# A nineteenth weight slot for the first expert round, in a tile whose tables are loaded again later

## The chip, the cores and the metric

The kernel runs on one core of one Trainium2 chip. The metric is the device time of one execution in microseconds (us), lower is better. Weights are float32 and come from the chip's memory (HBM) by DMA into on-chip memory (SBUF). Almost every weight transfer is one megabyte (1024 KB, "a matrix" below), asked for by SyncE (the queue SPq in the profile).

## The reference, cut to what matters

Two transformer blocks on 256 tokens of width 1024. The first ends in a hierarchical mixture of experts; the second is a block with neighbourhood attention, and its rotary embedding and window mask come from constant tables.

```python
def hierarchical_moe(h, w_rg, b_rg, w_re, b_re, w1, w3, w2):   # h: 256 x 1024
    g_logits = h @ w_rg + b_rg                 # 8 groups, one is chosen for each token
    e_logits = (h @ w_re + b_re).reshape(T, 8, 8)
    ...                                        # two of the group's 8 experts per token
    out = (silu(x @ w1[e]) * (x @ w3[e])) @ w2[e]     # 1024 -> 256 -> 1024, weighted and added

def second_block(x, c, ctx, ...):
    ...
    q = _apply_rope(_heads(parts[4]), cos, sin)
    k = _apply_rope(_heads(parts[5]), cos, sin)
    ...
    attn = _neighbourhood_attention(q, k, v, k_c, v_c, rpb[i])
```

## The kernel before

**Stages.** The kernel is one program with an instruction list written by hand for each engine and semaphores between them. Stage A (lines 637 to 643 on SyncE) streams the weights of the first block, `fills` 0 to NA-1, through a ring of eight one-megabyte slots: a slot is asked for again when the product that reads it is done. Then come the experts, and then the second block, whose fills NA and up go through the same eight slots (lines 697 to 704).

**Experts.** Tokens are sorted by group and cut into rounds of 64 slots; a round runs all eight experts of one group on its 64 tokens. Each round reads 24 matrices, j = 0 to 23 in `moe_order`: four "up" matrices (w1 and w3 of two experts) for pair 0, four for pair 1, two "down" matrices (w2) for pair 0 (j = 8, 9), four up for pair 2, two down (14, 15), four up for pair 3 (16 to 19), two down for pair 2 (20, 21) and two for pair 3 (22, 23). TensorE reads them in that order (`up`, line 1098, and `down`, line 1139), and each adds to the semaphore `moe_used`. Round 0 is group 0 for certain, so its weights are asked for before the router has spoken; from round 1 on, SyncE waits for `table` (line 680) and reads the group from a register. In rounds 1 to 4 TensorE also makes six products for the second block's context (lines 1106 to 1113), each with one matrix of its own (`context_dma`, line 678).

**Slots.** In all rounds matrices go through twelve slots in turn (`MRING = 12`): four "beside" the ring and the ring's eight. Matrix j of round 2 or later takes slot j % 12 and may be asked for once the matrix twelve earlier has been used (`used_before`, line 564). In rounds 0 and 1 six more slots are at hand, because their memory is not yet wanted for something else (`EXTRA = {0: 12, 1: 6}`, line 518): they take matrices 12 to 17 of round 0 and then 6 to 11 of round 1. So 18 matrices are on the chip or on their way before the first is used. `VC`, one of the six (number 2), takes 14 of round 0 and 8 of round 1.

**Requests before the first round.** SyncE asks in the order of line 656: 4, 5, 0 to 3, 12 to 17, then 6 to 11, which go into the ring's slots as the last products of stage A free them. Matrix 10 follows the context product `kc`, matrix 11 the product `pp` (line 756 in the profile); between the two TensorE runs the five small rank products (lines 1054 to 1058) that end in `rank_ps`. Then 18 to 23 follow `moe_used`, then round 1.

**Tables and small tensors.** `CST` holds all constant columns: 512 in a first load (line 633; ident, ustrict, ones) and 1331 in a second (line 641, behind fill 1: cosT, sinT, winmask, of 1024 columns together, and small ones). `QKN`, `ONB` and `RW` (norm gains and router weights) are tiles of their own, loaded by ScalarE's queue. `ustrict` and `RW` are last read by the router and rank products just ahead of the experts, `QKN` and `ONB` earlier. cosT and sinT are first read by VectorE at lines 2370 and 2373, winmask by GpSimd at line 1800, all in the second block.

Of the kernel before, what the change touches and what calls it, by code (L numbers as in the profile page):

```python
# [61 lines left out]
BY_COLUMNS = np.arange(T).reshape(T // GW, GW // 8, 8).transpose(1, 0, 2).reshape(-1)  # L62
NEAR = P + 32
CONST_COLS, _at = {}, 0
for _name, _n in (("ident", 128), ("ustrict", 128), ("ones", 256), ("cosT", 256), ("sinT", 256),
                  ("winmask", 2 * T), ("invfreq", 16), ("iota_slot", 128), ("rev8", 8), ("pick16", 16), ("row0", 128), ("round_id", ROUNDS)):
    CONST_COLS[_name] = (_at, _n)
    _at += _n
NCONST = _at

FIRST = CONST_COLS["cosT"][0]


def constants():

    c = np.zeros((P, NCONST), np.float32)

    def put(name, value):
        a, n = CONST_COLS[name]
        c[:, a:a + n] = value  # L80

    i = np.arange(P)
    put("ident", np.eye(P))
    put("ustrict", i[:, None] < i[None, :])
    put("ones", 1.0)

    half = HD // 2
    inv = 10000.0 ** (-np.arange(0, half, 2, dtype=np.float32) / np.float32(half))
    t = BY_COLUMNS
    d = np.arange(P) % HD  # L90
    where = np.where(d[:, None] < 32, (t // GW)[None, :], (t % GW)[None, :]).astype(np.float32)
    ang = where * inv.astype(np.float32)[d % 16][:, None]
    put("cosT", np.cos(ang.astype(np.float64)))

    put("sinT", np.sin(ang.astype(np.float64)) * np.where(i % 32 < 16, -1.0, 1.0)[:, None])
    col = BY_COLUMNS % GW
    for tile in range(2):
        qc, kc = col[tile * P:tile * P + P], col
        start = np.clip(qc - WIN // 2, 0, GW - WIN)
        inside = (kc[None, :] >= start[:, None]) & (kc[None, :] < start[:, None] + WIN)  # L100
        at = CONST_COLS["winmask"][0] + tile * T
        c[:, at:at + T] = np.where(inside, 0.0, -1e30)
    put("invfreq", 10000.0 ** (-np.arange(16, dtype=np.float32) / np.float32(16)))
    put("iota_slot", np.arange(P) % SLOT)
    put("rev8", 8 - np.arange(8))
    put("pick16", i[:, None] % 32 == np.arange(16)[None, :])
    put("row0", (i % 32 == 0)[:, None])
    put("round_id", np.arange(ROUNDS))
    m = np.zeros((P, 6, P), np.float32)
    s, t2 = i[:, None], i[None, :]  # L110
    m[:, 0] = s // 64 == t2 // 64
    m[:, 1] = s // 32 == t2 // 32
    m[:, 2] = s // 16 == t2 // 16
    m[:, 3] = s // 8 == t2 // 8
    m[:, 4] = (s // 8 == t2 // 8) & (s > t2)
    m[:, 5] = s == t2
    return c, m


def build(nc, a, out):  # L120
    with ExitStack() as ctx:
# [14 lines left out]
        CST = sb("CST", [P, NCONST])  # L136
        MSK = sb("MSK", [P, 6, P], U8)
        VEC = sb("VEC", [P, NVEC])
        QKN = sb("QKN", [P, 2, QK])
        ONB = sb("ONB", [P, GK])  # L140
        RB = sb("RB", [P, 72])
        RW = sb("RW", [P, DK, 72])
        LNM = sb("LNM", [P, DK])
        PG = sb("PG", [P, D])
        POSI = sb("POSI", [P, TT], I32)
        SM = sb("SM", [P, 1200])
# [30 lines left out]

        def const(name):
            at, n = CONST_COLS[name]
            return CST[:, at:at + n]  # L180

        def vec(name, k=0, n=1):
# [333 lines left out]

        MRING = 12
        beside = area(M0 - 2048, 6, 2048)
        EXTRA = {0: 12, 1: 6}
        extra_pairs = [beside[:, 4:6, :], None, AR[:, 0:4096].rearrange("p (w n) -> p w n", w=2)]  # L520
        extra_single = [VC.rearrange("p t c -> p (t c)"), area(5120, 2048)]

        def extra_at(j, r):

            if isinstance(r, int) and r in EXTRA and 0 <= j - EXTRA[r] < 6:
                return j - EXTRA[r]
            return None

        def ring_at(j, r):

            if isinstance(r, int) and r < 2:
                turns = [(q, i) for q in range(2) for i in range(NM) if extra_at(i, q) is None]
                n = turns.index((r, j))
                return n % MRING, 16 * (n // MRING + 1)
            return j % MRING, r * 32 + 16 * (j // MRING)
# [11 lines left out]

        def expert_slot(j, r):
            x = extra_at(j, r)
            if x in (2, 3):  # L550
                return extra_single[x - 2]
            return expert_pair(j - j % 2, r)[:, j % 2, :]

        def arrived(j, r):

            x = extra_at(j, r)
            if x is None:
                m, n = ring_at(j, r)
                return f"arr_m{m}", n
            if x in (2, 3):  # L560
                return f"arr_x{x}", 16 * (r + 1)
            return f"arr_x{x - x % 2}", 32 * (r + 1)

        def used_before(j, r):

            if not (isinstance(r, int) and r < 2):
                return r * NM + (j - MRING + 1)
            x = extra_at(j, r)
            if x is not None:
                return EXTRA[0] + x + 1 if r else None  # L570
            turns = [(q, i) for q in range(2) for i in range(NM) if extra_at(i, q) is None]
            n = turns.index((r, j))
            if n < MRING:
                return None
            q, i = turns[n - MRING]
            return q * NM + i + 1
# [4 lines left out]
        SET = 5  # L581


        CTX_SLOT = [extra_single[1], extra_pairs[0][:, 0, :]]

        def ctx_slot(n):
            return CTX_SLOT[n % 2].rearrange("p (k n) -> p k n", k=DK)
# [12 lines left out]
            _, k, n = fills[f]  # L600
            return ring[:, slot_of(f), 0:k * n].rearrange("p (k n) -> p k n", k=k)

        EARLY, SMALL = 16, 16 * 12

        NORMS = ["x", "lat", "ctx", "qk", "o", "hm", "ple", "two", "y"]
        NORMED = [n for n in NORMS if n not in ("x", "hm", "ple", "y")]
# [18 lines left out]
        def _(sp):  # L625

            for half in range(2):
                ks = slice(4 * half, 4 * half + 4)
                sp.dma_start(XT[:, ks, :], a["xT"][:, ks, :]).then_inc(S(f"x_in{half}"), 16)
                sp.dma_start(slot_view(0)[:, ks, :], fills[0][0][:, ks, :])\  # L630
                  .then_inc(S("second_half" if half else f"arr_a{slot_of(0)}"), 16)
            sp.dma_start(X, a["x"][0].rearrange("(t p) d -> p t d", p=P)).then_inc(S("xrow_in"), 16)
            sp.dma_start(CST[:, 0:FIRST], a["consts"][:, 0:FIRST]).then_inc(S("early_in"), 16)

            def stream_a():
                for f in range(1, NA):
                    if f >= RING:
                        sp.wait_ge(S("res_a"), last_result[f - RING] + 1)
                    sp.dma_start(slot_view(f), fills[f][0]).then_inc(S(f"arr_a{slot_of(f)}"), 16)
                    if f == 1:  # L640
                        sp.dma_start(CST[:, FIRST:NCONST], a["consts"][:, FIRST:NCONST]).then_inc(S("small_in"), 16)

            stream_a()

# [8 lines left out]
                    src = a[name][0, bass.ds(g * EPG + e, 1), :, :].rearrange("o (p k) n -> p (o k) n", p=P)  # L653
                    sp.dma_start(dst.rearrange("p (k n) -> p k n", k=DK), src).then_inc(there, 16)

            for j in (4, 5, 0, 1, 2, 3, 12, 13, 14, 15, 16, 17, 6, 7, 8, 9, 10, 11):
                if MRING - RING <= j < MRING:
                    f = NA - MRING + j
                    sp.wait_ge(S("res_a"), last_result[f] + 1)
                    if f in summed_until:  # L660
                        sp.wait_ge(S("seven_dve"), summed_until[f])
                else:
                    sp.wait_ge(S("merged"), 4)
                if j == 16:

                    sp.wait_ge(S("seven_dve"), step("out", "C21"))
                expert_dma(j, 0, 0)
            for j in range(18, NM):
                sp.wait_ge(S("moe_used"), used_before(j, 0))
                expert_dma(j, 0, 0)  # L670

            def context_dma(n):

                if n < 2:
                    sp.wait_ge(S("moe_used"), NM + EXTRA[1] + (3, 0)[n] + 1)
                else:
                    sp.wait_ge(S("ctx_ps"), n - 1)
                sp.dma_start(ctx_slot(n), CTX[n][0][0]).then_inc(S(ctx_arrived(n)[0]), 16)
# [2 lines left out]
            ctx_behind = {(1, 23): 0, (2, 15): 1, (2, 23): 2, (3, 15): 3, (3, 23): 4, (4, 22): 5}  # L681
            for r in range(1, SET):
                g = sp.value_load(RT[0:1, r + 1:r + 2], min_val=0, max_val=NG - 1)
                for j in range(NM):
                    sp.wait_ge(S("moe_used"), used_before(j, r))
                    expert_dma(j, r, g)
                    if (r, j) in ctx_behind:
# [9 lines left out]
            for f in range(NA, NA + NC_):  # L697
# [4 lines left out]
                if f - RING in summed_until:  # L702
                    sp.wait_ge(S("seven_dve"), summed_until[f - RING])
                sp.dma_start(slot_view(f), fills[f][0]).then_inc(S(f"arr_a{slot_of(f)}"), 16)

            sp.wait_ge(S("na_nmax"), H2 * TT)
            for g in range(GW // 8):
# [15 lines left out]
        def _(pe):  # L723
# [110 lines left out]

            for ks in (range(4), range(4, 8)):
                if ks[0]:
                    pe.wait_ge(S("second_half"), 16)
                for part in range(2):
                    product(of["cq"][0], XT, parts=(part,), ks=ks,
                            ahead=(lambda k: pe.wait_ge(S("hT_dve" if k < 4 else "hT_act"), k % 4 + 1)) if part == 0 else None)  # L840
# [209 lines left out]
            product(of["kc"][0], HT, parts=(1,))  # L1050

            pe.wait_ge(S("group"), 1)
            U, ONE = const("ustrict"), const("ones")[:, 0:P]
            pe.matmul(B[5][:, 0:8], U, GOH[:, 0, :], start=True, stop=True)
            pe.matmul(B[5][:, 8:16], ONE, GOH[:, 0, :], start=True, stop=False)
            pe.matmul(B[5][:, 8:16], U, GOH[:, 1, :], start=False, stop=True)
# [647 lines left out]
        def _(pool):  # L1704
# [87 lines left out]
                return BM[:, n % 4].rearrange("p (b k) -> p b k", b=4)[:, 0:4:3, :]  # L1792

            nc.gpsimd.memset(BM[:, :, P:P + T], 0.0)
            for n in range(4):
                bias_dma(n)
            for n in range(H2 * TT):
# [12 lines left out]
        def _(dve):  # L1810
# [551 lines left out]
            for m in range(8):  # L2362
# [3 lines left out]
                i = (of["q2"] + of["k2"])[m]  # L2366
                dve.wait_ge(S("emptied_act"), emptied[i][1])
                d3 = dst.rearrange("p (a t) -> p a t", a=2)
                link(V_.stream_shuffle(dst, RAW[:, m % 2, :], [(lane + 16) % 32 for lane in range(32)]))
                V_.tensor_tensor(d3, d3, over(const("sinT").unsqueeze(1), 2, T), ALU.mult)  # L2370
                raw = RAW[:, m % 2, :].rearrange("p (a t) -> p a t", a=2)
# [176 lines left out]
```

## Time and profile before

| | us |
|---|---|
| three runs | 1199.32, 1198.98, 1202.13 (median 1199.32) |
| the profiled execution | 1198.61 |
| its span, first to last instruction | 1196.8 |
| TensorE busy | 1144.1 (96%) |
| VectorE, ScalarE, GpSimd busy | 508.1, 238.4, 113.5 |
| transferred | 325.75 MB, mean 272 GB/s |

The span leaves 1.8 us of the execution outside. Times in the profile run from the span's start. The chain that ended last goes back from the last instruction to what released each step: TensorE holds 84% of it, DMA 8%, VectorE 3%. The busy share of TensorE is a mean over stages with different limits; the transfers run at full rate only in a part of the span. A request's time to landing runs from its issue on SyncE to its last byte's semaphore.

### The profile page before, as it was taken

Reading aid. Unit: us, or ns where it says so; the run is one execution under the profiler, and the core shown is the slowest. Engines: PE = TensorE matmul, PEld = TensorE weight load, DVE = VectorE, ACT = ScalarE, POOL = GpSimd, SP = SyncE. Lnnn points to the kernel's source line nnn. Section 1 sums busy time; section 2 is a strip of 40 time slices with the busy share of each in tenths; the row PEclk is TensorE's granted clock in tenths of the full one; section 3 lists DMA queues with packets and bytes.
Section 4 is the critical chain, followed back from the end, with each engine's and each line's share of the span. In section 5 each row is a group of like instructions: output and inputs, shape, how many; then the busy total and the mean of one; then the engine's idle time right before and its main releaser. Section 6 shows DMA issues by size and latency. Waiting matters only on the chain.

```text
span 1196.8 us, 13043 instructions
## 1 busy us (share of the span) xinstructions
PE 1144.1 (96%) x5136; PEld 655.7 (55%) x5136; DVE 508.1 (42%) x850; ACT 238.4 (20%) x455; POOL 113.5 (9%) x116
## 2 busy tenths in 40 slices
PE   7999999999999999999989889899999999999995
PEld 6877888857434454544433333354448844457642
DVE  2246547474121202011202020476755666666676
ACT  3222664103000001010100000122001011058611
POOL 0016334000000000000000000000000020046300
PEclk9999999999999999999989999999999999999998
DMA  9999323287999999999999999954455454462310
GB/s 315 364 301 342 108 106 100 82 340 296 382 421 414 408 408 420 415 414 420 415 421 422 421 423 421 362 186 140 141 176 194 159 180 154 140 215 94 111 22 35
DMA packets 117334, 325.75 MB, mean 272 GB/s; under 512 B 8992, under 2 KB 62368, under 8 KB 92704
## 3 DMA queue, kind: packets, MB, share of 16 engines
q1 hardware_dynamic: 111464, 317.24, 70.1%
q0 software_dynamic: 1536, 4.20, 1.1%
q10 hardware_dynamic: 4280, 3.57, 0.9%
q8 instruction: 37, 0.61, 0.2%
q14 instruction: 17, 0.14, 0.0%
HBM read 322.89 MB, written 1.05 MB: 271 GB/s over the span
## 4 chain that ended last, share of the span: by engine, by line
PE 84%; DMA 8%; DVE 3%; ACT 2%; issue 1%; SPq 1%; POOL 1%; DVEq 0%; POOLq 0%; ACTq 0%
PE bank L774 23%; PE bank L1098 16%; PE bank L753 16%; PE bank L1139 7%; DMA AR<-in_w 7%; PE bank L756 4%; PE bank L1074 2%; PE bank L1110 2%; PE bank L1113 2%; PE bank L1262 1%; PE bank L1282 1%; PE bank L1250 1%; PE bank L1177 1%; DMA ring<-in_w_in 1%; PE bank L1125 1%
## 5 line engine op out<-in xcount | busy, mean ns | idle before, releaser
L753 PE MATMUL bank<-HT,ring 128*128 128x256 f32 x864 | 192.8, 381 | 0.7 <-DMA ring<-in_w_in 0.7
L1098 PE MATMUL bank<-ring,AR 128*64 128x512 f32 x608 | 173.9, 612 | 14.5 <-DMA AR<-in_w 10.1
L753 PEld LDWEIGHTS bank<-HT,ring 128*128 128x128 f32 x864 | 162.7, 190 | 28.5 <-issue 6.5
L2261 DVE TENSOR_TENSOR AR<-AR,bank 128x256 f32<-128x256 f32 x32 | 13.5, 421 | 273.5 <-ACT AR L1521 273.0
L1098 PE MATMUL bank<-AR 128*64 128x512 f32 x416 | 127.1, 609 | 0.7 <-DMA AR<-in_w 0.6
L774 PE MATMUL bank<-ring,AR 128*128 128x512 f32 x280 | 122.1, 594 | 3.0 <-DVE AR L1841 1.8
L1098 PEld LDWEIGHTS bank<-ring,AR 128*64 128x64 f32 x608 | 50.9, 140 | 106.0 <-issue 102.9
L774 PE MATMUL bank<-ring,HN 128*128 128x512 f32 x224 | 97.3, 592 | 0.0
L774 PEld LDWEIGHTS bank<-ring,AR 128*128 128x128 f32 x280 | 52.5, 190 | 68.4 <-issue 66.8
L1139 PE MATMUL bank<-ring,AR 128*64 128x512 f32 x352 | 79.6, 594 | 0.0
L1708 POOL TENSOR_TENSOR SM<-SM 128x2 f32<-128x2 f32 (+3 forms) x8 | 11.6, 1449 | 681.1 <-DVE SM L1823 641.4
L774 PE MATMUL bank<-ring,HT 128*128 128x512 f32 x168 | 73.7, 592 | 0.0
L774 PEld LDWEIGHTS bank<-ring,HN 128*128 128x128 f32 x224 | 42.6, 190 | 53.5 <-issue 53.3
L2276 DVE TENSOR_TENSOR HN<-HN,bank 128x512 f32<-128x512 f32 x32 | 31.1, 1039 | 84.8 <-PE bank L1177 84.8
L1098 PEld LDWEIGHTS bank<-AR 128*64 128x64 f32 x416 | 38.3, 139 | 40.5 <-issue 40.1
L1528 ACT ACTIVATE AR<-bank 128x256 f32<-128x256 f32 x32 | 12.3, 383 | 208.2 <-PE bank L1125 208.2
L774 PEld LDWEIGHTS bank<-ring,HT 128*128 128x128 f32 x168 | 31.7, 190 | 38.3 <-issue 38.0
L1139 PEld LDWEIGHTS bank<-ring,AR 128*64 128x64 f32 x352 | 24.6, 137 | 47.1 <-issue 43.2
L1521 ACT ACTIVATE AR<-bank 128x256 f32<-128x256 f32 x32 | 12.3, 383 | 144.5 <-PE bank L1098 144.5
L1872 DVE TENSOR_TENSOR ring<-ring 128x2048 f32<-128x2048 f32 x12 | 28.0, 2331 | 23.6 <-PE bank L774 23.6
L756 PE MATMUL bank<-ring,AR 128*128 128x256 f32 (+1 forms) x136 | 29.6, 377 | 7.6 <-DMA ring<-in_w_in 7.3
L1139 PE MATMUL bank<-AR 128*64 128x512 f32 x160 | 36.3, 593 | 0.0
(362 smaller groups left out, 1369.6 us busy)
## 6 DMA issues: line engine op xcount, KB each, us to landing
ring<-in_w SPq DMA_DIRECT2D x120, 1024.0 KB, 16.7
AR<-in_w SPq DMA_DIRECT2D x72, 1024.0 KB, 14.8
ring<-in_w_in SPq DMA_DIRECT2D x60, 1024.0 KB, 7.3
ring<-in_w_mod SPq DMA_DIRECT2D x12, 1024.0 KB, 10.0
AR<-in_w_in SPq DMA_DIRECT2D x6, 1024.0 KB, 17.8
ring<-in_w_out SPq DMA_DIRECT2D x4, 1024.0 KB, 5.0
ring<-in_w_ple_gate SPq DMA_DIRECT2D x4, 1024.0 KB, 10.7
AR<-in_bias POOLq DMA_DIRECT2D x32, 128.0 KB, 2.6
```

The costliest lines, as they stand in the source:

```text
L753: mm = pe.matmul(bank[:, part * T:part * T + T], w[:, k, c0 + part * P:c0 + part * P + P], act[:, k, :], start=(k == 0), stop=(k == k_n - 1))
L756: mm = pe.matmul(bank[:, part * 256:part * 256 + n], act[:, k, part * P:part * P + P], w[:, k, c0:c0 + n], start=(k == 0), stop=(k == k_n ...
L774: mm = pe.matmul(bank[:, :], stationary(k), slot_view(f)[:, k, :], start=(k == 0), stop=(k == 3))
L1074: mm = pe.matmul(B[0][:, k * SLOT:k * SLOT + SLOT], HN[:, t, k * P:k * P + P], SELR[:, t, :], start=(t == 0), stop=(t == TT - 1))
L1098: mm = pe.matmul(bank[e * SLOT:e * SLOT + SLOT, :].rearrange("p (w n) -> p w n", w=2), XG[:, k, :], w, start=(k == 0), stop=(k == DK - 1))
L1110: mm = pe.matmul(bank[:, part * T:part * T + T], w[:, k, part * P:part * P + P], HT[:, k, :], start=(k == 0), stop=(k == DK - 1))
L1113: mm = pe.matmul(bank[:, part * 256:part * 256 + 256], HT[:, k, part * P:part * P + P], w[:, k, :], start=(k == 0), stop=(k == DK - 1))
L1139: mm = pe.matmul(B[5][half * SLOT:half * SLOT + SLOT, :], HHT[:, p % 2, c, e * SLOT:e * SLOT + SLOT], w[:, c, half * 512:half * 512 + 512] ...
L1521: nc.scalar.activation(SGM[:, p % 2], B[3 + p % 2][:, 0:FE], ACT.Sigmoid).then_inc(S("moe_sig"), 1)
L1872: V_.tensor_tensor(w22, w22, w11, ALU.subtract).then_inc(S("seven_dve"), 1)
L2261: V_.tensor_tensor(SGM[:, p % 2], SGM[:, p % 2], bank[:, 0:FE], ALU.mult).then_inc(S("moe_silu"), 1)
L2276: ins = V_.tensor_tensor(hn, hn, B[SCATTER[2 * t + half]][:, :].rearrange("p (q k) -> p q k", k=DK), ALU.add)
```

## The change

A tile `LATE` of 2048 columns (one matrix) takes in cosT, sinT, winmask (columns 0 to 1023), ustrict (1024 to 1151), RW, QKN and ONB. At the start only the last four are loaded; the first three, 512 KB, are loaded behind the experts, behind fill NA+7. In between, the whole tile is slot number 6 of the extra ones and holds matrix 20 of round 0, asked for between 10 and 11, once `rank_ps` says that ustrict has been read. The memory used is the same. In round 1, matrix 8 no longer uses `VC`: it takes the next turn of the twelve slots, and is asked for ahead of matrix 0 of its round, so that 36 turns remain in rounds 0 and 1. SyncE's list of requests has one more small transfer at the start (ustrict, 64 KB) and one later (512 KB); the second table load shrinks from 1331 to 307 columns and the first from 512 to 384. VectorE and GpSimd wait for the late load before they read the tables.

```diff
+for _name, _n in (("ident", 128), ("ones", 256), ("invfreq", 16), ("iota_slot", 128), ("rev8", 8), ("pick16", 16),
+                  ("row0", 128), ("round_id", ROUNDS),
+                  ("ustrict", 128), ("cosT", 256), ("sinT", 256), ("winmask", 2 * T)):
...
+FIRST, NCONST, NALL = CONST_COLS["invfreq"][0], CONST_COLS["ustrict"][0], _at
...
+        LATE = sb("LATE", [P, 2048])
+        NLATE = NALL - CONST_COLS["cosT"][0]
+        UST = LATE[:, NLATE:NLATE + P]
+        RW = LATE[:, 1152:1728].rearrange("p (k n) -> p k n", k=DK)
+        QKN = LATE[:, 1728:1728 + 2 * QK].rearrange("p (a b) -> p a b", a=2)
+        ONB = LATE[:, 1920:1920 + GK]
...
-        EXTRA = {0: 12, 1: 6}
+        EXTRA = {(0, 12): 0, (0, 13): 1, (0, 14): 2, (0, 15): 3, (0, 16): 4, (0, 17): 5, (0, 20): 6,
+                 (1, 6): 0, (1, 7): 1, (1, 9): 3, (1, 10): 4, (1, 11): 5}
+
+        ORDER = [list(range(NM)), [8] + [j for j in range(NM) if j != 8]]
...
-        extra_single = [VC.rearrange("p t c -> p (t c)"), area(5120, 2048)]
+        extra_single = {2: VC.rearrange("p t c -> p (t c)"), 3: area(5120, 2048), 6: LATE[:, :]}
...
-                turns = [(q, i) for q in range(2) for i in range(NM) if extra_at(i, q) is None]
+                turns = [(q, i) for q in range(2) for i in ORDER[q] if extra_at(i, q) is None]
...
                     if f == 1:
                         sp.dma_start(CST[:, FIRST:NCONST], a["consts"][:, FIRST:NCONST]).then_inc(S("small_in"), 16)
+                        sp.dma_start(UST, a["consts"][:, NCONST:NCONST + P]).then_inc(S("small_in"), 16)
...
-            for j in (4, 5, 0, 1, 2, 3, 12, 13, 14, 15, 16, 17, 6, 7, 8, 9, 10, 11):
+            for j in (4, 5, 0, 1, 2, 3, 12, 13, 14, 15, 16, 17, 6, 7, 8, 9, 10, 20, 11):
...
+                elif j == 20:
+
+                    sp.wait_ge(S("rank_ps"), 1)
...
-            for j in range(18, NM):
+            for j in (18, 19, 21, 22, 23):
...
-                for j in range(NM):
+                for j in ORDER[r] if r < 2 else range(NM):
...
                 sp.dma_start(slot_view(f), fills[f][0]).then_inc(S(f"arr_a{slot_of(f)}"), 16)
+                if f == NA + RING - 1:
+                    sp.dma_start(LATE[:, 0:NLATE], a["consts"][:, NALL - NLATE:NALL]).then_inc(S("early_in"), 16)
...
             nc.gpsimd.memset(BM[:, :, P:P + T], 0.0)
+            pool.wait_ge(S("early_in"), 32)
...
                 d3 = dst.rearrange("p (a t) -> p a t", a=2)
+                dve.wait_ge(S("early_in"), 32)
```

## Rows read from the trace of the kernel before

**Rows 1.** The page, 40 slices of the span (29.9 us each): GB/s transferred.

```profile
GB/s 315 364 301 342 108 106 100 82 340 296 382 421 414 408 408 420 415 414 420 415 421 422 421 423 421 362 186 140 141 176 194 159 180 154 140 215 94 111 22 35
```

**Rows 2.** Chain that ended last, in order of time: start us, us, what.

```profile
9.60 12.01 DMA ring<-in_w_in
21.66 27.89 PE bank L753 x128
...
538.14 11.39 DMA AR<-in_w
...
731.56 3.65 PE bank L1098 x16
```

**Rows 3.** TensorE's waits, 293 to 536 us: who for whom, total us, times, longest.

```profile
PE bank L1177 <- ACT AR L1535: 0.7, 1, 0.7
```

**Rows 4.** TensorE's waits, 536 to 790 us.

```profile
PE bank L1098 <- DMA AR<-in_w: 10.6, 5, 3.8
PE bank L1098 <- DMA ring<-in_w: 4.3, 3, 2.1
```

**Rows 5.** Timeline of SyncE's requests: start us, us, queue, line, xcount.

```profile
270.25 0.80 SPq L654 DMA_DIRECT2D AR<-in_w  x2
...
281.54 12.06 SPq L654 DMA_DIRECT2D ring<-in_w  x2
300.28 0.80 SPq L654 DMA_DIRECT2D AR<-in_w  x2
...
391.26 1.91 SPq L654 DMA_DIRECT2D ring<-in_w  x2
409.00 0.81 SPq L654 DMA_DIRECT2D AR<-in_w  x2
...
473.36 0.81 SPq L654 DMA_DIRECT2D AR<-in_w  x2
```

**Rows 6.** Busy time in stretches: us, PE, PEld, DVE, ACT, POOL, PEclk, DMA share, GB/s.

```profile
290.00:300.00 10.00, 10.00 (x54) 4.90 (x52) 0.77 (x2) 1.88 (x2) 0.00 (x0) 1.00 0.31 109
410.00:411.00 1.00, 1.00 (x8) 0.39 (x6) 0.96 (x3) 0.00 (x0) 0.00 (x0) 1.00 0.62 197
```

**Rows 7.** Landing of the request issued at 392.83 (matrix 11 of round 2).

```profile
DMA to landing us min/median/max: 18.7/18.7/18.7
```

**Rows 8.** Landing of the request issued at 409.00 (matrix 12 of round 2).

```profile
DMA to landing us min/median/max: 5.4/5.4/5.4
```

**Rows 9.** Landing of the request issued at 739.76 (last of the experts).

```profile
DMA to landing us min/median/max: 16.5/16.5/16.5
```

**Rows 10.** Landing of the request issued at 293.27 (matrix 11 of round 0).

```profile
DMA to landing us min/median/max: 4.8/4.8/4.8
```

**Rows 11.** Landing of the request issued at 300.28 (matrix 18 of round 0).

```profile
DMA to landing us min/median/max: 6.3/6.3/6.3
```

**Rows 12.** Landings of the requests issued at 250.01 and 270.25, in this order.

```profile
DMA to landing us min/median/max: 22.0/22.0/22.0
...
DMA to landing us min/median/max: 6.0/6.0/6.0
```

**Rows 13.** Landing of the request issued at 246.03 (first of a burst of eight).

```profile
DMA to landing us min/median/max: 7.5/7.5/7.5
```

**Rows 14.** Timeline of 18 to 22 us: HT on VectorE, and TensorE's first product that reads it.

```profile
18.83 2.48 DVE L1933 TENSOR_TENSOR HT<-AR,bank 128x512 f32<-128x512 f32 x4 [1.60 <-PE bank L845]
21.66 8.69 PE L753 MATMUL bank<-HT,ring 128*128 128x256 f32 x39 [0.69 <-DMA ring<-in_w_in]
```

**Rows 15.** SyncE around the late load; first readers of the tables (VectorE, GpSimd).

```profile
759.84 9.96 SPq L704 DMA_DIRECT2D ring<-in_w_in  x3
784.26 10.67 SPq L704 DMA_DIRECT2D ring<-in_w_in  x4
...
910.37 0.69 DVE L2370 TENSOR_TENSOR AR<-AR,CST 128x512 f32<-128x512 f32 x1
...
964.35 0.95 POOL L1794 MEMSET AR<- 128x1024 f32 x1 [163.70 <-DVE AR L2360]
```

More of the change, by code:

```diff
@@ L64 @@
 CONST_COLS, _at = {}, 0
-for _name, _n in (("ident", 128), ("ustrict", 128), ("ones", 256), ("cosT", 256), ("sinT", 256),
-                  ("winmask", 2 * T), ("invfreq", 16), ("iota_slot", 128), ("rev8", 8), ("pick16", 16), ("row0", 128), ("round_id", ROUNDS)):
+for _name, _n in (("ident", 128), ("ones", 256), ("invfreq", 16), ("iota_slot", 128), ("rev8", 8), ("pick16", 16),
+                  ("row0", 128), ("round_id", ROUNDS),
+                  ("ustrict", 128), ("cosT", 256), ("sinT", 256), ("winmask", 2 * T)):
     CONST_COLS[_name] = (_at, _n)
     _at += _n
-NCONST = _at
-FIRST = CONST_COLS["cosT"][0]
+FIRST, NCONST, NALL = CONST_COLS["invfreq"][0], CONST_COLS["ustrict"][0], _at
 def constants():
-    c = np.zeros((P, NCONST), np.float32)
+    c = np.zeros((P, NALL), np.float32)
     def put(name, value):
@@ L138, in build @@
         VEC = sb("VEC", [P, NVEC])
-        QKN = sb("QKN", [P, 2, QK])
-        ONB = sb("ONB", [P, GK])
         RB = sb("RB", [P, 72])
-        RW = sb("RW", [P, DK, 72])
         LNM = sb("LNM", [P, DK])
+        LATE = sb("LATE", [P, 2048])
[4 more added lines that the diff above has]
+        ONB = LATE[:, 1920:1920 + GK]
         PG = sb("PG", [P, D])
@@ L179, in const @@
             at, n = CONST_COLS[name]
+            if at > NCONST:
+                at -= CONST_COLS["cosT"][0]
+                return LATE[:, at:at + n]
             return CST[:, at:at + n]
@@ L518, in build @@
         beside = area(M0 - 2048, 6, 2048)
-        EXTRA = {0: 12, 1: 6}
+        EXTRA = {(0, 12): 0, (0, 13): 1, (0, 14): 2, (0, 15): 3, (0, 16): 4, (0, 17): 5, (0, 20): 6,
+                 (1, 6): 0, (1, 7): 1, (1, 9): 3, (1, 10): 4, (1, 11): 5}
+        ORDER = [list(range(NM)), [8] + [j for j in range(NM) if j != 8]]
         extra_pairs = [beside[:, 4:6, :], None, AR[:, 0:4096].rearrange("p (w n) -> p w n", w=2)]
-        extra_single = [VC.rearrange("p t c -> p (t c)"), area(5120, 2048)]
+        extra_single = {2: VC.rearrange("p t c -> p (t c)"), 3: area(5120, 2048), 6: LATE[:, :]}
         def extra_at(j, r):
-            if isinstance(r, int) and r in EXTRA and 0 <= j - EXTRA[r] < 6:
-                return j - EXTRA[r]
-            return None
+            return EXTRA.get((r, j)) if isinstance(r, int) else None
         def ring_at(j, r):
             if isinstance(r, int) and r < 2:
-                turns = [(q, i) for q in range(2) for i in range(NM) if extra_at(i, q) is None]
+                turns = [(q, i) for q in range(2) for i in ORDER[q] if extra_at(i, q) is None]
                 n = turns.index((r, j))
@@ L549, in expert_slot @@
             x = extra_at(j, r)
-            if x in (2, 3):
-                return extra_single[x - 2]
-            return expert_pair(j - j % 2, r)[:, j % 2, :]
+            if x in extra_single:
+                return extra_single[x]
+            if x is not None:
+                return expert_pair(j - j % 2, r)[:, j % 2, :]
+            m = ring_at(j, r)[0]
+            return beside[:, m, :] if m < MRING - RING else ring[:, (C_BASE + m - (MRING - RING)) % RING, :]
         def arrived(j, r):
@@ L559, in arrived @@
                 return f"arr_m{m}", n
+            if x == 6:
+                return "single", 32
             if x in (2, 3):
@@ L569, in used_before @@
             if x is not None:
-                return EXTRA[0] + x + 1 if r else None
-            turns = [(q, i) for q in range(2) for i in range(NM) if extra_at(i, q) is None]
+                past = [q * NM + i + 1 for (q, i), y in EXTRA.items() if y == x and (q, i) < (r, j)]
+                return max(past, default=None)
+            turns = [(q, i) for q in range(2) for i in ORDER[q] if extra_at(i, q) is None]
             n = turns.index((r, j))
@@ L581, in build @@
         SET = 5
-        CTX_SLOT = [extra_single[1], extra_pairs[0][:, 0, :]]
+        CTX_SLOT = [extra_single[3], extra_pairs[0][:, 0, :]]
         def ctx_slot(n):
@@ L601, in slot_view @@
             return ring[:, slot_of(f), 0:k * n].rearrange("p (k n) -> p k n", k=k)
-        EARLY, SMALL = 16, 16 * 12
+        EARLY, SMALL = 16, 16 * 13
         NORMS = ["x", "lat", "ctx", "qk", "o", "hm", "ple", "two", "y"]
@@ L630, in _ @@
                 sp.dma_start(slot_view(0)[:, ks, :], fills[0][0][:, ks, :])\
-                  .then_inc(S("second_half" if half else f"arr_a{slot_of(0)}"), 16)
+                  .then_inc(S("single" if half else f"arr_a{slot_of(0)}"), 16)
             sp.dma_start(X, a["x"][0].rearrange("(t p) d -> p t d", p=P)).then_inc(S("xrow_in"), 16)
@@ L674, in context_dma @@
                 if n < 2:
-                    sp.wait_ge(S("moe_used"), NM + EXTRA[1] + (3, 0)[n] + 1)
+                    sp.wait_ge(S("moe_used"), (NM + 10, NM + 7)[n])
                 else:
@@ L836, in _ @@
                 if ks[0]:
-                    pe.wait_ge(S("second_half"), 16)
+                    pe.wait_ge(S("single"), 16)
                 for part in range(2):
@@ L1052, in _ @@
             pe.wait_ge(S("group"), 1)
-            U, ONE = const("ustrict"), const("ones")[:, 0:P]
+            U, ONE = UST, const("ones")[:, 0:P]
             pe.matmul(B[5][:, 0:8], U, GOH[:, 0, :], start=True, stop=True)
```

## The prediction

> **What bounds the kernel now.** I began with the page's row of GB/s [rows 1]: 340, 296 and 382 in the slices from 239 to 329 us, then 403 to 423 without a break to 748. That is where the experts' weights come in, and in that stretch the transfers are at their ceiling. The chain of waits [rows 2] shows which side decides. From 293 to 538 us it is TensorE all the way, and TensorE's list of waits agrees: between 293 and 536 us it waited for no transfer at all, 0.7 us for ScalarE being everything [rows 3]. From 538 us on, DMA pieces stand in the chain, the last ending at 731.56 [rows 2], and TensorE loses 10.6 + 4.3 = 14.9 us to expert weights [rows 4]. So the early rounds are bound by TensorE and live off the lead that was loaded before them; when it is used up, the kernel goes at the pace of the transfers. The end of the experts is therefore "when the transfers became continuous" plus "what was left to transfer", and one matrix more ahead of that point could be worth one matrix of transfer.
>
> What one matrix costs comes from two landings. Matrix 12 of round 2 lands at 409.00 + 5.4 = 414.4 us [rows 5, 8] and the last expert matrix at 739.76 + 16.5 = 756.3 [rows 9], with 136 landings from one to the other (11 more of round 2, 120 of five rounds and five for the context): 341.9 / 136 = **2.5 us** each.
>
> **Where the queue is dry.** Before the first round all 18 slots are asked for. Between 290 and 300 us only 109 GB/s move [rows 6]: matrix 10 of round 0 is asked for at 281.54, matrix 11 at 293.27 and lands at 298.1 [rows 5, 10], the next ones at 300.28, when the first four slots come free [rows 5]. The new slot puts matrix 20 here, asked for at about 282.4 behind matrix 10: a transfer of 2.5 us in time that was idle. It frees nothing late, since 11 is still asked for at 293.27 and the burst of 300.28 is released by the same products.
>
> The question is whether the 2.5 us live until 538 us. They must pass the place where twelve slots bound the lead again. Twelve matrices of round 2 are held or asked for before its first four are used; matrix 12 can be asked for only at 409.00 [rows 5], a time that TensorE sets. The matrix ahead of it, 11, was asked for at 392.83 and landed 18.7 us later, at 411.5 [rows 7]. So **in the kernel before the queue had 2.5 us of work left** when the next request came, and even that was thin: the rate dips to 197 GB/s in the stretch 410 to 411 [rows 6].
>
> **The change, part by part.**
>
> 1. *Matrix 20 early.* Everything up to matrix 11 of round 2 is the same set of matrices in both kernels, so with one transferred in the gap the last of it lands 2.5 us sooner, at 409.0. The request for matrix 12 stays at 409.00. The lead therefore arrives at an empty queue and is lost there; what is left is the difference between two starts. Starting on a queue with 2.5 us left took 5.4 us from issue to landing [rows 8]. Starting on a dry one took 4.8 for a single request [rows 10], 6.3 for the first of a burst [rows 11], and 6.0 at 270.25, where the line still had 250.01 + 22.0 = 272.0, or 1.8 us [rows 12]. Matrix 12 comes at the head of a burst of five, like the one of 300.28, with a queue that runs out as it is issued: between 6.0 and 6.3, I take 6.15. Cost against before: 6.15 - 5.4 = **+0.75 us** for every later landing. Bounds: 4.8 gives -0.6; the worst start of a burst in this trace, 7.5 at 246.03 [rows 13], gives +2.1.
>
> [...]
>
> 2. *Matrix 8 of round 1 first.* It takes the turn of the slot after the last of round 0, waits for matrix 5 of round 0, and goes ahead of matrices 0 to 7. One matrix fewer of round 0 is left behind 300.28, so 0 to 7 of round 1 land when they did. No cost.
>
> 3. *Later thin places.* Should the queue run dry already between 330 and 409 us, that is the same 2.5 us lost sooner, not a second loss. Behind 409 the backlog is as it was, a little larger by part 1, since all landings are 0.75 later and TensorE's releases are not: at the same point of round 3, 473.36 [rows 5], nothing new happens. From 538 on TensorE waits for landings, so +0.75 there is +0.75 at the end.
>
> 4. *The start.* 512 KB fewer are loaded ahead of fill 2. TensorE's first product with HT waits 0.69 us for it, until 21.66 [rows 14]; it lands at 9.60 + 12.01 [rows 2]. At the 315 GB/s of the first slice [rows 1] 524,000 bytes are 1.7 us, so fill 2 is there in time, although the added 64 KB request moves its issue by some 0.4 us (two requests take 0.80 [rows 5]). HT itself is written from 18.83 on, in four pieces [rows 14], so it does not become the next wait. Gain: at most 0.69, and I take **-0.65 us**. Everything after it, the times of 293, 300 and 409 us too, follows TensorE and moves with it.
>
> 5. *The late load and the waits for it.* SyncE issues fill NA+7 by 769.80 and has nothing to ask for until 784.26 [rows 15]; 512 KB fit between, with landing by about 782. If that cover were gone it would cost its transfer, 1.3 us, once. VectorE first reads sinT at 910.37, GpSimd passes its memset at 964.35 [rows 15]: both waits are met more than 100 us before. Behind VectorE's wait stand the rotary products, behind GpSimd's the bias loads, neither held. Eight waits already met on VectorE are nothing beside 0.69 us instructions. SyncE's wait on `rank_ps` has only matrix 11 behind it, which waits eleven microseconds longer anyway. 0.
>
> **Sum.** 1198.61 - 0.65 + 0.75 = 1198.7 us against the profiled execution, which lay 0.7 under the median of the three runs, 1199.32. For a median I therefore say 1199.4: no change. A measurement of this kernel tells about 0.3%, 3.6 us, from no change.
>
> **Rivals.**
>
> *A, the lead survives.* All 2.5 us reach the end and the start adds 0.65: 1199.3 - 3.1 = 1196.2. It needs the twelve slots never to run dry again. For it: rounds from 538 on are paid in full by transfers [rows 4]. Against it: landing at 411.5 against request at 409.00 [rows 5, 7]. Even this is not beyond 0.3%. Chance 0.12.
>
> *B, slower.* Place: the restart at 409 us. If a burst on an empty queue costs more than the rows of 270 and 300 say, as at 246.03 (7.5 us for the first landing), all later landings are 2.1 us later, and with the start's gain the kernel takes 1199.3 + 1.5 = 1200.8. It decides from a restart above 6.1 us, where the start's 0.65 is used up; to pass 0.3% the restart would have to take 9.7 us, for which there is no row. Chance 0.14.
>
> *C, the change does not do what it says.* Matrix 20 is asked for after the gap, or not transferred in it, because the rank products end late or the queue is held. Then only the start remains: 1199.3 - 0.65 = 1198.7. Against it: the rank products lie before `pp`, and matrix 11, which follows `pp`, is asked for at 293.27. Chance 0.05.
>
> *D, the start gives nothing* because another small request in SyncE's list holds fill 2: with +0.75, 1200.1. Chance 0.07.
>
> My forecast, the lead spent at 409 us, has the rest, 0.62, with 1197.9 to 1200.3 as its own range from the bounds of 4.8 and 7.5 on one side and a little noise on the other.
>
> **How the numbers follow.** Every case lies within 3.6 us of before, so "same" has nearly all; 0.07 for each side stand for the ends of A and B, a start worth more than its visible wait, and a price that no row shows. The range reaches to A at 1196.2 and past B, and the three runs themselves reach 1202.13: 1196.2 to 1201.6.
>
> **What would show it.** In the profile after: the row of 290 to 300 us moves about one megabyte more (some 210 GB/s in place of 109). Matrix 11 of round 2 lands by 409, and between 408 and 412 us there is a hole in the transfers where before there was a dip; matrix 12 lands 6.0 to 6.3 us after its request. The first product with HT starts at about 21.0 with no wait. TensorE's waits from 536 to 790 us stay at about 15 us: if they fall by 2.5 and the end of the experts moves by over 2 us, rival A was right and step 1 wrong. If the hole is longer than 3 us, it is B. If the stretch of 290 to 300 us is unchanged, it is C.

## The result, and the profile after

The changed kernel is slower: 1204.16 us median of 16 runs, against 1200.32 us of the kernel before in 16 runs beside it; the ratio is 1.0025, 95% interval 1.0017 to 1.0032, or 3.0 us (2.0 to 3.8). The profiled execution took 1203.63 us with a span of 1201.8, 5.0 more than the span before. More runs also moved the kernel before from 1199.3 to 1200.3, one microsecond of the distance between 1204.16 and the forecast of 1199.4.

The page after, GB/s in 40 slices (now 30.0 us each):

```profile
GB/s 298 363 306 334 105 106 106 90 338 316 407 363 385 421 407 421 415 413 422 414 421 422 422 422 421 332 222 140 140 175 178 171 170 164 140 212 96 110 22 35
```

Slices ten and eleven (270 to 330 us) carry more than before, 316 and 407 against 296 and 382 [rows 1]: the nineteenth matrix. The next two, to 390 us, carry less: 363 and 385 against 421 and 414, where before nothing was missing. SyncE's requests there, as before in [rows 5]:

```profile
334.02 1.81 SPq L669 DMA_DIRECT2D AR<-in_w  x4
337.92 2.05 SPq L665 DMA_DIRECT2D AR<-in_w  x2
341.50 20.93 SPq L669 DMA_DIRECT2D ring<-in_w  x4
362.52 1.69 SPq L665 DMA_DIRECT2D ring<-in_w  x3
```

The group of four that begins at 341.50 holds matrices 16 to 19 of round 1 and lasts 20.9 us: 16 is asked for at 341.50, 17 not before 361.10. SyncE's own waits from 340 to 366 us (who for whom, total us, times, longest) name what it waited for:

```profile
SPq L669 <- PE bank L1159: 20.6, 2, 19.2
```

L1159 is `down`: matrix 8 of the round. The stretches (us, PE, PEld, DVE, ACT, POOL, PEclk, DMA share, GB/s):

```profile
358.00:359.00 1.00, 1.00 (x8) 0.31 (x6) 0.00 (x0) 0.00 (x0) 0.00 (x0) 1.00 0.00 0
359.00:360.00 1.00, 1.00 (x6) 0.29 (x4) 0.17 (x1) 0.38 (x1) 0.00 (x0) 1.00 0.00 0
360.00:361.00 1.00, 1.00 (x8) 0.40 (x6) 0.73 (x2) 0.00 (x0) 0.00 (x0) 1.00 0.00 0
361.00:362.00 1.00, 1.00 (x8) 0.32 (x6) 0.00 (x0) 0.00 (x0) 0.00 (x0) 1.00 0.00 0
362.00:363.00 1.00, 1.00 (x6) 0.29 (x4) 0.00 (x0) 0.00 (x0) 0.00 (x0) 1.00 0.85 164
```

In the kernel before the same four microseconds ran at 410 to 434 GB/s:

```profile
358.00:359.00 1.00, 1.00 (x6) 0.29 (x4) 0.00 (x0) 0.00 (x0) 0.00 (x0) 1.00 0.99 410
...
361.00:362.00 1.00, 1.00 (x6) 0.29 (x4) 0.12 (x1) 0.00 (x0) 0.00 (x0) 1.00 1.01 418
```

**Where the 5.0 us come from**, by landings of the same matrix in both profiles. Matrix 16 of round 1 was asked for at 341.50 and landed 17.1 us later, at 358.6, and matrix 17 was asked for at 361.10 and landed 4.9 later, at 366.0:

```profile
L669 SPq DMA_DIRECT2D ring<-in_w x1: 333/333/333, 341.5 to 341.5; - x1
DMA to landing us min/median/max: 17.1/17.1/17.1
...
L669 SPq DMA_DIRECT2D ring<-in_w x1: 333/333/333, 361.1 to 361.1; - x1
DMA to landing us min/median/max: 4.9/4.9/4.9
```

Before, 17 was asked for at 341.71 and landed 22.2 us later, at 363.9, one step of 2.5 behind 16 at 361.4. So the changed kernel was 2.8 us ahead at matrix 16 (2.5 from the new slot, 0.35 from the start) and 2.1 behind at matrix 17. The hole cost 7.4 - 2.5 = 4.9 us, twice what the slot had brought. One landing later in the round, at 382 us, came 3.9 us behind the one before it in place of 2.5, another 1.4. At matrix 12 of round 2 the distance is 3.4 us (408.64 + 9.1 = 417.8 against 414.4). It does not stay there: single late landings, now in the one profile and now in the other, bring it down to 1.9 in round 4 and back to 3.3 in round 5, and at the last expert matrix, landed at 744.94 + 14.8 = 759.7, it is 3.5. So the hole itself accounts for 2.1 us of the distance, and late landings for 1.4.

The rest arises at TensorE's last wait for a weight. The chain of waits:

```profile
717.92 16.99 DMA AR<-in_w
734.91 0.14 issue
735.04 5.35 PE bank L1118 x16
```

Before, that product began at 731.56 and took 3.65 us [rows 2]. The stretches around it, after:

```profile
730.00:735.00 5.00, 1.23 (x6) 0.14 (x2) 0.00 (x0) 0.00 (x0) 0.00 (x0) 1.00 1.02 424
735.00:741.00 6.00, 5.96 (x20) 2.28 (x22) 0.00 (x0) 0.14 (x1) 0.00 (x0) 0.72 1.02 423
```

TensorE was busy for 1.23 of 5 us, and then had a mean granted clock of 0.72 over six, part of it at 1.2 GHz in place of 2.4; before, with 2.90 of 5 us busy, the clock stayed at 1.00 in the six that followed. That is 1.7 us: 3.5 + 1.7 is the 5.0 of the spans, less 0.2. But the odd one of the two is the profile before. From the start of this product to the end of the span it has 465.2 us, the changed kernel 466.8, and the seven experiments below 466.7 to 468.9, those that beat the kernel before among them: five of them have a 5.35 us product at that place, and in the other two the clock fell at about 770 us. The execution profiled before also took 1.7 us less than the median of its 16 runs. So the 1.7 us is not shown to come from the change. Nor does the longer wait alone decide it: with 8 back in VC (the first experiment) TensorE was busy for as little of the 5 us before this product, the clock stayed at 1.00 in the six that followed, and fell later:

```profile
726.00:731.00 5.00, 1.20 (x7) 0.18 (x3) 0.00 (x0) 0.00 (x0) 0.00 (x0) 1.00 1.01 419
731.00:737.00 6.00, 6.00 (x28) 2.32 (x30) 0.00 (x0) 0.38 (x1) 0.00 (x0) 1.00 1.01 419
770.00:774.00 4.00, 4.00 (x6) 1.54 (x5) 3.41 (x6) 0.42 (x2) 0.00 (x0) 0.58 1.05 385
```

TensorE's waits for weights, now also ahead of 536 us, where [rows 3] had none (the first line), and from 536 to 800 us, against 10.6 and 4.3 [rows 4]:

```profile
PE bank L1118 <- DMA AR<-in_w: 1.2, 2, 1.0
...
PE bank L1118 <- DMA AR<-in_w: 13.5, 6, 3.8
PE bank L1118 <- DMA ring<-in_w: 6.5, 4, 2.1
```

### The profile page after: what moved, and what is told of

Same layout as the page of the kernel before. It is cut to its first block, busy times and chain, and to the rows that moved or that the text cites. A ratio compares the mean times of both kernels' runs of the same rounds, so it can differ in the third digit from the quotient of the medians.

```text
span 1201.8 us, 13053 instructions
## 1 busy us (share of the span) xinstructions
PE 1143.9 (95%) x5136; PEld 656.2 (55%) x5136; DVE 508.4 (42%) x850; ACT 238.4 (20%) x455; POOL 113.3 (9%) x116
## 4 chain that ended last, share of the span: by engine, by line
PE 80%; DMA 12%; DVE 3%; ACT 1%; issue 1%; POOL 1%; SPq 0%; DVEq 0%; POOLq 0%; ACTq 0%
PE bank L794 23%; PE bank L773 16%; PE bank L1118 15%; DMA AR<-in_w 10%; PE bank L1159 6%; PE bank L776 5%; PE bank L1094 2%; PE bank L1133 2%; PE bank L1130 2%; DMA ring<-in_w 1%; PE bank L1282 1%; PE bank L1302 1%; PE bank L1270 1%; PE bank L896 1%; PE bank L1197 1%
## 5 line engine op out<-in xcount | busy, mean ns | idle before, releaser
L1118 PE MATMUL bank<-AR 128*64 128x512 f32 x416 | 125.9, 605 | 2.9 <-DMA AR<-in_w 2.7
L1159 PE MATMUL bank<-ring,AR 128*64 128x512 f32 x352 | 79.8, 594 | 0.0
L1159 PEld LDWEIGHTS bank<-ring,AR 128*64 128x64 f32 x352 | 24.6, 137 | 47.1 <-issue 43.6
L1094 PEld LDWEIGHTS bank<-AR,HN 128*128 128x128 f32 x288 | 33.0, 192 | 5.2 <-issue 4.9
## 6 DMA issues: line engine op xcount, KB each, us to landing
ring<-in_w_mod SPq DMA_DIRECT2D x12, 1024.0 KB, 10.6
```

What stands on the lines that cost most here:

```text
L1094: mm = pe.matmul(B[0][:, k * SLOT:k * SLOT + SLOT], HN[:, t, k * P:k * P + P], SELR[:, t, :], start=(t == 0), stop=(t == TT - 1))
L1118: mm = pe.matmul(bank[e * SLOT:e * SLOT + SLOT, :].rearrange("p (w n) -> p w n", w=2), XG[:, k, :], w, start=(k == 0), stop=(k == DK - 1))
L1159: mm = pe.matmul(B[5][half * SLOT:half * SLOT + SLOT, :], HHT[:, p % 2, c, e * SLOT:e * SLOT + SLOT], w[:, c, half * 512:half * 512 + 512] ...
```

## The experiments

The question was which part of the change holds the loss, and whether the recorded forecast of the place at 409 us was right, which the hole at 360 had covered. Ratios are against the kernel before in runs beside it.

### Matrix 8 of round 1 back in VC

```diff
-                 (1, 6): 0, (1, 7): 1, (1, 9): 3, (1, 10): 4, (1, 11): 5}
+                 (1, 6): 0, (1, 7): 1, (1, 8): 2, (1, 9): 3, (1, 10): 4, (1, 11): 5}
-        ORDER = [list(range(NM)), [8] + [j for j in range(NM) if j != 8]]
+        TURNS_2 = [(0, i) for i in range(NM) if (0, i) not in EXTRA] + [None] +\
+                  [(1, i) for i in range(NM) if (1, i) not in EXTRA]
...
```

> The changed kernel with matrix 8 of round 1 back in VC, its slot's turn left idle; 20 of round 0 still in LATE. Theory H (held slot): in the changed kernel matrix 8, asked for first, holds its slot until it is used, the request for matrix 17 of round 1 waits for it until 361.1 us, all requests behind it stand in SyncE's order, and the queue runs dry (landings 358.6 and then 366.0, 7.4 apart in place of 2.5). Then here 17 is asked for at about 351, every landing to 409 us follows 2.5 us behind the last, and matrix 12 of round 2 lands at 414 to 415, not 417.8. What the time is then depends on the recorded forecast: lead lost at 409, time of the kernel before +-1 us; lead kept, 2.9 us under it. Theory T (moved tables): the loss is in the start, the waits for the late load or the reload, so it stays: 3 to 4 us over the kernel before. Theory O (the extra 2.5 us are lost at 409 only, as recorded): no change against the changed kernel either.

Measured: ratio 0.9990 (0.9981 to 0.9999), 1.2 us under the kernel before and 4.2 under the changed one. The requests of the same place, and the stretches of 358 to 362 and around 409 us:

```profile
341.68 10.49 SPq L669 DMA_DIRECT2D ring<-in_w  x4
352.26 8.08 SPq L665 DMA_DIRECT2D ring<-in_w  x4
```

```profile
358.00:362.00 4.00, 4.00 (x22) 1.37 (x20) 0.91 (x2) 0.38 (x1) 0.00 (x0) 1.00 1.01 420
408.00:410.00 2.00, 2.00 (x14) 1.04 (x12) 0.55 (x3) 0.72 (x2) 0.00 (x0) 1.00 0.47 70
```

The four now take 10.5 us and the hole is gone; theory H holds, T and O fall. (Matrix 17 is asked for at about 342, right behind 16; I had written 351.) And at 409 us there is now the dry queue of the record: 70 GB/s in two microseconds. Matrix 12 of round 2:

```profile
L669 SPq DMA_DIRECT2D AR<-in_w x1: 332/332/332, 408.8 to 408.8; - x1
DMA to landing us min/median/max: 5.0/5.0/5.0
```

It lands at 413.9, 0.55 before the kernel before, not 0.75 after it: the mechanism of the record was there, its price too high.

### The lead taken away, the slot map kept

```diff
-            for j in (4, 5, 0, 1, 2, 3, 12, 13, 14, 15, 16, 17, 6, 7, 8, 9, 10, 20, 11):
+            for j in (4, 5, 0, 1, 2, 3, 12, 13, 14, 15, 16, 17, 6, 7, 8, 9, 10, 11):
-            for j in (18, 19, 21, 22, 23):
-                sp.wait_ge(S("moe_used"), used_before(j, 0))
+            for j in (18, 19, 20, 21, 22, 23):
+                if j != 20:
+                    sp.wait_ge(S("moe_used"), used_before(j, 0))
...
```

> The changed kernel, but matrix 20 of round 0 is asked for in its turn behind 19, so nothing more is transferred in the dry stretch of 290 to 300 us; slots and the order of round 1 as in the changed kernel. Theory H: the queue reaches the same request at 361.1 with its last landing at 361.1 in place of 358.6, so the hole is nearly gone but the restart is as late, because the request's time is set by TensorE: landing of 17 at 366.0 to 367.3, time equal to the changed kernel or up to 1.3 us over it. That would show that the nineteenth slot's lead was spent in the hole. If the lead had been carried through, this kernel would be 2.5 us slower than the changed one.

Measured: 1.0028 (1.0017 to 1.0038), the same as the changed kernel. The request comes at the same place in TensorE's work, and lands as long after it:

```profile
L669 SPq DMA_DIRECT2D ring<-in_w x1: 333/333/333, 360.7 to 360.7; - x1
DMA to landing us min/median/max: 4.9/4.9/4.9
```

So in the changed kernel the nineteenth matrix was worth nothing that these runs can measure: its lead arrived at a request whose time TensorE sets, and was waited away there.

### The tables alone

```diff
-        EXTRA = {(0, 12): 0, (0, 13): 1, (0, 14): 2, (0, 15): 3, (0, 16): 4, (0, 17): 5, (0, 20): 6,
-                 (1, 6): 0, (1, 7): 1, (1, 9): 3, (1, 10): 4, (1, 11): 5}
-        ORDER = [list(range(NM)), [8] + [j for j in range(NM) if j != 8]]
+        EXTRA = {(0, 12): 0, (0, 13): 1, (0, 14): 2, (0, 15): 3, (0, 16): 4, (0, 17): 5,
+                 (1, 6): 0, (1, 7): 1, (1, 8): 2, (1, 9): 3, (1, 10): 4, (1, 11): 5}
+        ORDER = [list(range(NM)), list(range(NM))]
...
-            for j in (4, 5, 0, 1, 2, 3, 12, 13, 14, 15, 16, 17, 6, 7, 8, 9, 10, 20, 11):
+            for j in (4, 5, 0, 1, 2, 3, 12, 13, 14, 15, 16, 17, 6, 7, 8, 9, 10, 11):
...
```

> Tables as in the changed kernel (LATE, smaller first loads, late reload, its waits), slots and requests as in the kernel before. Theory H: only the start's gain of 0.4 us is left, time 0.0 to 0.7 us under the kernel before. Theory T: the whole loss is here, 3 to 4 us over the kernel before.

Measured: 1.0001 (0.9992 to 1.0011). No loss can be measured in the moved tables, the late load and its waits, and no gain at the start. Here the first round began at 293.77 us, in the changed kernel at 292.88, before at 293.24: with the same start these two kernels differ by 0.9 us, more than I had hoped to gain.

### Only the request behind the held slot moved

```diff
+        ASK = [8, 0, 1, 2, 3, 4, 5, 6, 7, 9, 10, 11, 12, 13, 14, 15, 16, 18, 19, 20, 21, 17, 22, 23]
...
-                for j in ORDER[r] if r < 2 else range(NM):
+                for j in ASK if r < 2 else range(NM):
```

> The changed kernel with one request moved: 17 of round 1 is asked for behind 18 to 21, whose slots are free by about 351. Matrix 8 still holds its slot to 361. Theory H, in its form that the loss is the blocking of the requests behind 17: no hole at 359 to 361, matrix 12 of round 2 lands at 414 to 415 instead of 417.8, time within 1 us of the run that gives 8 back to VC. If the loss were the lost slot itself (one matrix less ahead), it would stay at 3 to 4 us over the kernel before.

Measured: 0.9990 (0.9980 to 0.9999), the same as with 8 in VC. Matrix 17 is still asked for at 361.26, but no longer stands ahead of the others:

```profile
341.66 10.49 SPq L670 DMA_DIRECT2D ring<-in_w  x3
352.25 0.85 SPq L666 DMA_DIRECT2D ring<-in_w  x2
361.26 0.33 SPq L670 DMA_DIRECT2D ring<-in_w  x1
```

```profile
358.00:362.00 4.00, 4.00 (x22) 1.39 (x20) 0.91 (x2) 0.38 (x1) 0.00 (x0) 1.00 1.01 422
```

Four requests for slots that were free by about 353 us had stood behind one for a slot that was held to 361. The loss was in SyncE's order, not in the slot. It is one request moved, and it takes back the 3 us and one more.

### Is 409 us the next place?

Three kernels use LATE again, always for matrix 20, asked for behind 11 of its round, its turn of the twelve slots left idle. They stand on the kernel with 8 in VC. In the one with rounds 0 to 3:

```diff
+                 (1, 20): 6, (2, 20): 6, (3, 20): 6}
...
+            x = extra_at(j, r)
+            if x == 6 and r > 1:
+                return (r - 1) * NM + 21
...
-                for j in range(NM):
+                for j in list(range(12)) + [20] + [j for j in range(12, NM) if j != 20] if r < 4 else range(NM):
```

> As the run that gives 8 back to VC, and LATE is used again: matrix 20 of rounds 1, 2 and 3 goes there too, asked for right behind matrix 11 of its round, its turn of the twelve slots left idle. Theory W (the twelve slots are the narrow place): the lead of 2.5 us now passes 409 us, since 20 of round 2 is transferred between 11 and 12 of round 2; matrix 12 of round 2 lands about as in the run with 8 in VC, 413.8, but with one matrix more behind it, so the last expert landing comes 2 to 2.5 us earlier than there, and the time is 2.0 to 2.5 us under it, 3.0 to 3.8 us under the kernel before. If the queue runs dry in another place, or the asking out of the order of use makes TensorE wait as much, the time equals that of the run with 8 in VC.

With rounds 0 and 1 alone:

```diff
-                 (1, 20): 6, (2, 20): 6, (3, 20): 6}
+                 (1, 20): 6}
...
-                for j in list(range(12)) + [20] + [j for j in range(12, NM) if j != 20] if r < 4 else range(NM):
+                for j in list(range(12)) + [20] + [j for j in range(12, NM) if j != 20] if r < 2 else range(NM):
```

> The same, but LATE is used in rounds 0 and 1 alone, so nothing is there to transfer between 11 and 12 of round 2. Theory W: the queue is dry at 409 us as with 8 in VC, matrix 12 of round 2 is asked for at 408.8 and lands about 5.0 us later, the time equals the run with 8 in VC (within 0.6 us) and is 2.0 to 2.5 us over the one with rounds 0 to 3. If it was enough to keep the lead in round 1, it is as fast as that one.

And with rounds 0 to 2 (the same two lines with `(2, 20): 6` and `r < 3`):

> The run with LATE used in rounds 0 and 1, plus round 2: one matrix more, the one that is transferred between 11 and 12 of round 2. If 409 us is the one place where the lead was still lost, this is as fast as the run with rounds 0 to 3: 2.5 to 4 us under the kernel before and about 2.5 under rounds 0 and 1. At 473 us, where 12 of round 3 is asked for, about 2.3 us of work are left in the queue, enough to lose at most 0.4. If the lead is lost there as well, only the run with rounds 0 to 3 is faster and this one stays at 1 us under the kernel before.

| LATE holds matrix 20 of rounds | runs | median us | ratio | interval |
|---|---|---|---|---|
| 0 (8 in VC) | 11 | 1199.73 | 0.9990 | 0.9981 to 0.9999 |
| 0, 1 | 11 | 1199.68 | 0.9996 | 0.9987 to 1.0005 |
| 0, 1, 2 | 9 | 1197.96 | 0.9979 | 0.9968 to 0.9990 |
| 0, 1, 2, 3 | 5 | **1196.92** | 0.9965 | 0.9951 to 0.9979 |

Rounds 0 and 1 gain nothing over round 0. With the matrix of round 2 as well, which fills the time between 11 and 12 of that round, the time falls by 2.0 us (0.9996 to 0.9979), though the two intervals just overlap; the version with rounds 0 to 3 lies below the intervals of both kernels that stop ahead of 409 us. Around 409 us, first with rounds 0 and 1, then with rounds 0 to 3:

```profile
408.00:410.00 2.00, 2.00 (x14) 1.06 (x14) 0.74 (x4) 0.72 (x2) 0.00 (x0) 1.00 0.31 37
```

```profile
408.00:410.00 2.00, 2.00 (x14) 0.98 (x12) 0.26 (x2) 0.71 (x2) 0.00 (x0) 1.00 0.87 365
```

and the request that fills it, with its neighbours in the timeline of rounds 0 to 3:

```profile
391.40 1.91 SPq L674 DMA_DIRECT2D ring<-in_w  x2
393.40 0.40 SPq L670 DMA_DIRECT2D LATE<-in_w  x1
409.14 0.81 SPq L674 DMA_DIRECT2D AR<-in_w  x2
```

The last expert matrix there lands at 754.2 us, 2.1 earlier than in the kernel before and 1.5 earlier than with 8 in VC (739.20 + 16.5 = 755.7):

```profile
L670 SPq DMA_DIRECT2D ring<-in_w x1: 333/333/333, 739.4 to 739.4; - x1
DMA to landing us min/median/max: 14.8/14.8/14.8
```

The version with rounds 0 to 3 beats both kernels: 4.2 us under the kernel before (2.5 to 5.9), 0.6% under the changed one by the two ratios. That is a little more than the 3.0 to 3.8 expected, within the interval. Rounds 0 to 2 came out 2.5 us under the kernel before, at the edge of the 2.5 to 4 expected. Whether round 3 adds something is open: the intervals of the last two rows overlap, and the profiled execution of rounds 0 to 2 had a first landing 7.6 us after the request at 409 us, the longest there in any profile. The traces speak against round 3: when matrix 12 of it is asked for, at about 473 us, the kernels without its matrix in LATE still had 5.0 to 5.2 us of work in the queue, not the 2.3 that I had written, and its landing followed 2.5 us behind the last, so no lead was lost there.

## Why the prediction was wrong

**The step that failed is part 2, matrix 8 of round 1.** It asked what matrix 8 waits for (5 of round 0, long used) and whether the matrices behind it land later (no), and set "No cost". It did not ask who comes next in the slot that 8 takes. Turn 17 of the twelve slots goes to 8, turn 29, in the same slot, to matrix 17 of its round. Before, turn 17 was matrix 23 of round 0, used by about 341; now it is a matrix that is asked for first and used ninth, at 361. The wait was in `used_before`, which the diff shows, and SyncE takes its requests in order, so 18 to 23 stood behind it. The experiments with 8 in VC and with 17 moved show it from both sides: each takes 4.2 us off the changed kernel. By the profile the hole cost 4.9 us. So part 2 should have carried between 4 and 5 us, against a lead of 2.5.

**Part 1, the lead lost where twelve slots bound it.** Not at work in the changed kernel, where the queue had been emptied earlier and had 6.7 us of work left at 409 us. With the hole removed it is as told: the queue runs dry at 408.8, and it takes a thirteenth matrix at that place to carry the lead past it. The price was mis-sized: 6.15 us for the restart, from two bursts; the kernels that ran dry measured 5.0, 5.3 and 4.8 at 409 and 4.9 twice at 361, so the sum should have said -0.4, near its lower bound of 4.8. The row of 6.3 was read rightly: at 300 us, on a dry queue as well, the first of the burst took 5.3 to 6.3 us in the nine profiles. It was a poor stand-in for 409 us; what makes 300 us dearer no run tells. The Trainium skill ("DMA: Bandwidth & Descriptors", anatomy of one DMA) gives, for loads issued by GpSimd, a fixed 2.0 us plus the bytes at 436 GB/s, by an estimate 4.4 us for a megabyte. These requests come from SyncE and took 0.4 to 0.9 us more; no run here issues a weight from GpSimd.

**Part 3** said that a queue dry earlier is the same 2.5 us lost sooner, not a second loss. The lead was lost sooner, as it says, but the restart was a second loss. With no lead at all (the second experiment) the queue ran dry just as the request came, at 360.7, and the landing still came 4.9 us behind the last in place of 2.5. Lead and restart together make the 4.9 us of the hole.

**Part 4, the start**: the wait for fill 2 is gone, as forecast (TensorE waited for no transfer between 18 and 24 us), but the first product with HT began at 21.40 in place of 21.66, since the products before it ran later. By the interval of the tables alone it is worth between 1.0 us gained and 1.3 lost. **Part 5**, the late load, was put at nothing; the same runs show no cost beyond that interval.

**The rivals.** B ended on the right side, in the wrong place: not a dear restart at 409 us but a hole at 360. A, the lead kept, is what the version with rounds 0 to 3 does. The signs named in advance served half: TensorE's waits from 536 us on grew from 14.9 to 20.0, which no case had; matrix 11 of round 2 landed at 415.3 and not by 409; and 290 to 300 us moved 164 GB/s and not 210, since matrix 20's transfer began before 290. (The row of GB/s from 329 to 748 us reads 408 to 423, not 403 to 423; nothing rests on it.)

## What to carry to other kernels

When a buffer's turn goes to something that is asked for early and used late, look up which request gets that buffer next: it inherits the wait, and where requests are issued in order, so do all behind it. A lead of prefetched data is worth what is left of it at the narrowest place between the prefetch and the first stall; find that place (request time against the landing of the request before it) and put the extra buffer to work there too. Here, with the blocked request out of the way, the memory bought 0.5 to 1.2 us by the ratios, hardly clear of nothing, in the kernels that stop using it ahead of 409 us, and 4 us in rounds 0 to 3.

## What the runs showed of the hardware

A megabyte asked for on a queue that had run dry, or was just doing so, landed 4.8 to 5.3 us after its request in five cases at 361 and 409 us, and 5.3 to 6.3 us in the nine profiles at 300 us. On a queue with 2.6 to 2.9 us of work left it took 5.3 (no gap to the landing before it, the tables alone), 5.4, 5.6 and 7.6 us in four kernels at 409 us, so a queue that still had work did not always go on without a gap; what the 7.6 is, no run tells. And single landings in the full stream came 3.1 to 4.0 us behind the one before, in place of 2.5, one to three in each profile, at about 331, 382, 436, 460, 540 and 598 us; each adds its 0.6 to 1.5 us to the landings that follow. Those at 382 (3.9 and 3.8 us) and 598 us (3.9 and 3.7) stand in the two profiles with the late restart at 361 us and in no other; whether it brings them, no run tells. Together with the clock behind the last wait, such landings are as large as what the change meant to gain, which is why one profile's ledger is not the ratio.
